# Gate projection moved from the projection stage into the first steps of the recurrence

### What does this kernel compute?

```python
h = rms_norm(x, norm_pre[l]) * (1.0 + scale) + shift
u = h @ w_in[l]                                   # (4096 x 1024) @ (1024 x 3720)
q, k, v, f_logit, z_rwkv, p_pool, g = jnp.split(u, IN_IDX, axis=-1)   # g: the last 1024 columns
y_fox = fox_attention(q, k, v, f_logit, ...)
y_rwkv = rwkv7_time_mix(z_rwkv, ...)
y_pool = multiscale_pool(p_pool, ...)
y = jnp.concatenate([y_fox, y_rwkv, y_pool], axis=-1) * jax.nn.silu(g)
x = x + gate * rms_norm(y @ w_out[l], norm_post[l])
```

### What does the change do?

The eight g jobs leave project. Their weights (the last 1024 columns of w_in) are loaded in prepare as float32 into m.wo, the space that later holds w_out, and are split into float16 pieces in place (m.woh, m.wol) beside the first eight jobs of block 1 in project. One of the two float16 pieces of each of the two h buffers changes place so that the own block's h survives project: its two pieces lie in m.y. In recur, eight gate_product calls run on TensorE in steps -5 to -1, in two PSUM banks (chain_banks) that the recurrence also uses; ScalarE takes the sigmoid, VectorE multiplies, and SyncE stores. w_out is then loaded from step 0 on, two tiles a step. In project, the pooled jobs now come last, and the own block's halo work is placed at earlier jobs. Several tiles become single instead of double (sq, squares).

```diff
@@ hymba_layer
+        m.y = ctx.enter_context(nc.sbuf_tensor("y", [P, BT // P, DM], F32))
+        m.wo = ctx.enter_context(nc.sbuf_tensor("wo", [P, KT + 1, DM], F32))
+        m.rinv = ctx.enter_context(nc.sbuf_tensor("rinv", [P, KT], F32))
+        pieces = m.wo[:, 0:KT, :].bitcast(F16)
+        m.woh, m.wol = pieces[:, :, 0:DM], pieces[:, :, DM:2 * DM]
-            m.wh = weights.enter_context(nc.sbuf_tensor("wh", [P, KT, D_IN], F16))
-            m.wl = weights.enter_context(nc.sbuf_tensor("wl", [P, KT, D_IN], F16))
+            m.wh = weights.enter_context(nc.sbuf_tensor("wh", [P, KT, G_COL], F16))
+            m.wl = weights.enter_context(nc.sbuf_tensor("wl", [P, KT, G_COL], F16))
@@ prepare
-                    sp.dma_start(wst[:, k % WS, :], a.w_in[0, k * P:(k + 1) * P, :]).then_inc(w_in[k % WS], 16)
+                    sp.dma_start(wst[k % WS], a.w_in[0, k * P:(k + 1) * P, 0:G_COL]).then_inc(w_in[k % WS], 16)
+                    sp.dma_start(m.wo[:, k + 1, :], a.w_in[0, k * P:(k + 1) * P, G_COL:]).then_inc(w_in[k % WS], 16)
@@ project
-        gates = [(OWN, "g", (t, j)) for t in range(4) for j in range(2)]
-        jobs += [(OWN, "q", n) for n in range(4)] + gates[0:5] + [(OWN, "p", n) for n in POOL_GROUPS_Z] + \
-            [(OWN, "r", n) for n in R_GROUPS] + gates[5:8]
+        jobs += [(OWN, "q", n) for n in range(4)] + [(OWN, "r", n) for n in R_GROUPS] + [(OWN, "p", n) for n in POOL_GROUPS_Z]
-        HALO_SQUARE, HALO_SUM, HALO_N, HALO_MM = 0, 6, 7, 9
+        HALO_SUM, HALO_N, HALO_MM = 2, 3, 5
-        sq = sb("sq", [P, 2, BT])
+        sq = sb("sq", [P, BT])
-        squares = [sig[:], pb[:, 0:BT]]
+        squares = [pb[:, 0:BT]]
...
+        def gate_weights_of(n):
+
+            return n - PER_BLOCK if PER_BLOCK <= n < PER_BLOCK + KT else None
...
+                    if (k := gate_weights_of(n)) is not None:
+                        if k:
+                            act.wait_ge(g_lo, k)
+                        nc.scalar.activation(m.woh[:, k, :], m.wo[:, k + 1, :], ACT.Copy, scale=m.rinv[:, k:k + 1]).then_inc(g_hi, 1)
...
+                    if (k := gate_weights_of(n)) is not None:
+                        dve.wait_ge(g_hi, k + 1)
+                        nc.vector.scalar_tensor_tensor(m.wol[:, k, :], m.wo[:, k + 1, :], m.rinv[:, k:k + 1], m.woh[:, k, :],
+                                                       ALU.mult, ALU.subtract).then_inc(g_lo, 1)
@@ recur
+        late = sb("late", [P, DM])
+        gated = [sb(f"gated{j}", [P, 512])[:] for j in range(2)]
+        GATE_JOBS = {(-5, "end"): (0, 1), (-4, "scores"): (2,), (-4, "end"): (3,), (-3, "scores"): (4,), (-3, "end"): (5,),
+                     (-2, "scores"): (6,), (-1, "end"): (7,)}
+        GATE_BANK = (1, 0, 1, 0, 1, 0, 0, 1)
+        GATED_AT = {-4: (0, 1), -3: (2, 3), -2: (4, 5), -1: (6,)}
@@ recur, sync, in the loop over the steps
-                    k = n + 2
-                    if 0 <= k < KT:
-                        if k >= 1:
-                            sp.wait_ge(w_in, 16 * k)
-                        sp.dma_start(m.wo[:, k + 1, :], a.w_out[0, k * P:(k + 1) * P, :]).then_inc(w_in, 16)
+                    for j in GATED_AT.get(n, (7,) if n == 0 else ()):
+                        sp.wait_ge(g_ready, j + 1)
+                        sp.dma_start(m.G[j // 2 * P:(j // 2 + 1) * P, j % 2 * 512:(j % 2 + 1) * 512], gated[j % 2]).then_inc(g_sent[j % 2], 16)
+                    if n == 0:
+                        sp.dma_start(m.wo[:, 0, :], a.norm_post[0:1, :].partition_broadcast(P)).then_inc(post_in, 16)
+                    if 0 <= n < KT // 2:
+                        for k in (2 * n, 2 * n + 1):
+                            if k >= 1:
+                                sp.wait_ge(w_in, 16 * k)
+                            sp.dma_start(m.wo[:, k + 1, :], a.w_out[0, k * P:(k + 1) * P, :]).then_inc(w_in, 16)
@@ recur, scalar
+                def gate_sigmoid(j):
+
+                    act.wait_ge(g_mm, j + 1)
+                    if j >= 2:
+                        act.wait_ge(g_sent[j % 2], 16 * (j // 2))
+                    activate(gated[j % 2], chain_banks[:, GATE_BANK[j], :], ACT.Sigmoid, scale=m.sc[:, 2:3]).then_inc(g_sig, 1)
...
                     if own(n - 2):
                         deviation_log(n - 2)
+                    for j in GATED_AT.get(n, ()):
+                        gate_sigmoid(j)
...
+                    if n == -1:
+                        gate_sigmoid(7)
@@ recur, tensor
+                def gate_product(j):
+
+                    t, c0, own_h = j // 2, j % 2 * 512, own_tokens(m)
+                    if j == 1:
+                        pe.wait_ge(cum_done, 1)
+                    if j == 7:
+                        pe.wait_ge(rows_made, 1)
+                    users = [i for i in range(j) if GATE_BANK[i] == GATE_BANK[j]]
+                    if users:
+                        pe.wait_ge(g_ready, users[-1] + 1)
+                    w = (m.woh, m.wol)
+                    for k in range(KT):
+                        for c, (l, r) in enumerate(((0, 0), (0, 1), (1, 0))):
+                            g = mm(chain_banks[:, GATE_BANK[j], :], own_h[l][:, k, t * P:(t + 1) * P], w[r][:, k, c0:c0 + 512],
+                                   start=(k == 0 and c == 0), stop=(k == KT - 1 and c == 2))
+                    g.then_inc(g_mm, 1)
...
                         pe.wait_ge(cum_done, 1)
+                        pe.wait_ge(g_ready, 5)
...
                         pe.wait_ge(rows_made, 1)
+                        pe.wait_ge(g_ready, 8)
...
                         b_scores(n + 3, 1)
+                    for j in GATE_JOBS.get((n, "scores"), ()):
+                        gate_product(j)
                     if there(n):
                         solve(n, 0)
...
                         turn(n + 1, 1)
+                    for j in GATE_JOBS.get((n, "end"), ()):
+                        gate_product(j)
@@ recur, vector
-                chain(nc.vector.memset(bank_s, 0.0))
+                def gate_times_sigmoid(j):
+
+                    dve.wait_ge(g_sig, j + 1)
+                    stt(gated[j % 2], chain_banks[:, GATE_BANK[j], :], m.sc[:, 2:3], gated[j % 2], ALU.mult, ALU.mult).then_inc(g_ready, 1)
+
                 for n in STEPS:
+                    for j in GATED_AT.get(n, ()):
+                        gate_times_sigmoid(j)
+                    if n == -1:
+                        dve.wait_ge(g_ready, 7)
+                        chain(nc.vector.memset(bank_s, 0.0))
...
+                    if n == -1:
+                        gate_times_sigmoid(7)
-                    if 0 <= n + 1 < KT:
-                        w_maximum(n + 1)
+                    if 1 <= n < 1 + KT // 2:
+                        w_maximum(2 * n - 2)
+                        w_maximum(2 * n - 1)
```

More of the change, by code:

```diff
@@ L100, in column, with own_tokens @@
     return v.rearrange("(p o) -> p o", o=1)
+def own_tokens(m):
+    halves = m.y[:].rearrange("p s c -> p (s c)").bitcast(F16).rearrange("p (l k t) -> p l k t", l=2, k=KT)
+    return halves[:, 0], halves[:, 1]
 def x_tiles(a, seq, j):
@@ L170, in prepare @@
         X_TILE = KT - 3
-        wst = sb("wst", [P, WS, D_IN])
+        wst = [m.y[:].rearrange("p s c -> p (s c)")[:, 0:G_COL]] + [sb(f"wst{j}", [P, G_COL])[:] for j in range(1, WS)]
         rowt = m.gate[:, 0:P]
@@ L177, in prepare @@
         total = m.gate[:, BT:2 * BT]
-        squares = [m.wl[:, KT - 1, 2 * j * BT:2 * (j + 1) * BT].bitcast(F32) for j in range(3)]
+        squares = [m.wl[:, KT - 1, 2 * j * BT:2 * (j + 1) * BT].bitcast(F32) for j in range(2)]
         rowmax = sb("rowmax", [P, KT])
-        rinv = sb("rinv", [P, KT])
+        gatemax = sb("gatemax", [P, KT])
+        rinv = m.rinv
         gcol = sb("gcol", [P, KT])
@@ L262, in _ @@
                     act.wait_ge(w_max, k + 1)
-                    nc.scalar.activation(m.wh[:, k, :], wst[:, k % WS, :], ACT.Copy,
+                    nc.scalar.activation(m.wh[:, k, :], wst[k % WS], ACT.Copy,
                                          scale=rinv[:, k:k + 1]).then_inc(w_hi, 1)
@@ L304, in row_scale @@
                 def row_scale(k):
-                    dve.wait_ge(w_in[k % WS], 16 * (k // WS + 1))
-                    chain(nc.vector.tensor_reduce(rowmax[:, k:k + 1], wst[:, k % WS, :], AX.X, ALU.max,
+                    dve.wait_ge(w_in[k % WS], 32 * (k // WS + 1))
+                    nc.vector.tensor_reduce(gatemax[:, k:k + 1], m.wo[:, k + 1, :], AX.X, ALU.max, apply_absolute_value=True)
+                    chain(nc.vector.tensor_reduce(rowmax[:, k:k + 1], wst[k % WS], AX.X, ALU.max,
                                                   apply_absolute_value=True))
+                    chain(nc.vector.tensor_tensor(rowmax[:, k:k + 1], rowmax[:, k:k + 1], gatemax[:, k:k + 1], ALU.max))
                     chain(nc.vector.tensor_scalar(rowmax[:, k:k + 1], rowmax[:, k:k + 1], 1e-20, 1.0 / TOP,
@@ L339, in _ @@
                     dve.wait_ge(w_hi, k + 1)
```

(69 more changed lines are left out.)

19 lines of the change are left out of this document (2 added, 17 removed).

### What does the profiler show before the change?

One profiled execution on the slowest core, in us unless ns is written; L12 is line 12 of the kernel. 1 busy time (PEld: TensorE's weight loads), 2 busy tenths in 40 slices (PEclk: granted clock), 3 DMA queues, 4 the chain that ended last, 5 costly groups with the idle time before them and its releaser, 6 DMA issues. The chain is left out here.

```text
span 1605.4 us, 26766 instructions; the slowest of 8 cores (1586.7 to 1605.4 us)
## 1 busy us (share of the span) xinstructions
PE 1410.4 (88%) x10231; PEld 979.8 (61%) x10231; DVE 1009.1 (63%) x1844; ACT 766.7 (48%) x1460; POOL 454.9 (28%) x568
## 2 busy tenths in 40 slices
PE   5787989999999999999963799999999957989967
PEld 5773546464646465665421688888888943666733
DVE  3687546465555555565234885789888627999732
ACT  2334333233333333334327474688786544767732
POOL 1011303031221303031233211213323013888812
PEclk9999999999999999999975595899999977999979
DMA  8951162515435351532132212222211108355021
GB/s 262 307 181 60 60 79 62 84 60 86 60 99 54 98 86 60 91 60 41 41 87 46 66 42 52 60 43 64 46 41 20 26 14 204 86 132 135 11 106 53
DMA packets 128502, 130.95 MB, mean 82 GB/s; under 512 B 79435, under 2 KB 105115, under 8 KB 123734
## 3 DMA queue, kind: packets, MB, share of 16 engines
q1 hardware_dynamic: 128151, 129.18, 33.8%
q0 software_dynamic: 224, 0.07, 0.2%
HBM read 93.21 MB, written 36.00 MB: 80 GB/s over the span
## 5 line engine op out<-in xcount | busy, mean ns | idle before, releaser
L556 PE MATMUL pmm<-hh,wh 128*128 128x512 f16 x640 | 244.9, 383 | 9.6 <-DVE hl L712 7.5
L556 PE MATMUL pmm<-hl,wh 128*128 128x512 f16 x640 | 244.5, 382 | 0.0
L556 PE MATMUL pmm<-hh,wl 128*128 128x512 f16 x640 | 244.3, 382 | 0.0
L729 DVE RECIPROCAL stdb<-stdb 128x512 f32<-128x512 f32 x36 | 120.6, 3349 | 115.3 <-ACT stdb L672 115.3
L2213 ACT ACTIVATE p<-psc,xb,sc 128x512 f32<-128x512 f32 (+1 forms) x176 | 128.2, 740 | 68.2 <-PE psc L2270 65.5
L828 POOL CAST stage<-qn 128x512 f16<-128x512 f32 x36 | 21.9, 609 | 465.5 <-DVE qn L735 465.5
L2191 POOL TENSOR_TENSOR plo<-p 128x512 f16<-128x512 f32 (+1 forms) x132 | 138.1, 1071 | 19.9 <-ACT p L2213 19.8
L556 PEld LDWEIGHTS pmm<-hh,wh 128*128 128x128 f16 x640 | 63.1, 99 | 91.2 <-issue 15.1
L556 PEld LDWEIGHTS pmm<-hl,wh 128*128 128x128 f16 x640 | 63.1, 99 | 83.2 <-issue 13.9
L556 PEld LDWEIGHTS pmm<-hh,wl 128*128 128x128 f16 x640 | 63.1, 99 | 77.0 <-issue 2.6
L280 PE MATMUL pcol<-ccol,adaw 128*128 128x1 f32 x384 | 82.8, 352 | 22.8 <-DMA adaw<-in_ada_w 22.8
(11 more groups left out here) (385 smaller groups left out, 3594.3 us busy)
## 6 DMA issues: line engine op xcount, KB each, us to landing
xt<-in_x SPq DMA_DIRECT2D x36, 512.0 KB, 8.6
wst<-in_w_in SPq DMA_DIRECT2D x8, 1860.0 KB
adaw<-in_ada_w SPq DMA_DIRECT2D x8, 1536.0 KB
scratch_z<-stage SPq DMA_DIRECT2D x42, 256.0 KB, 2.6
scratch_v<-vst SPq DMA_DIRECT2D x32, 260.0 KB, 8.9
v<-scratch_v SPq DMA_DIRECT2D x8, 1040.0 KB
scratch_k<-stage SPq DMA_DIRECT2D x32, 256.0 KB, 2.4
zf<-scratch_z SPq DMA_DIRECT2D x16, 256.0 KB, 2.6
```

The source lines that it names most:

```text
L556: mm = nc.tensor.matmul(out, lhs(l, k), rhs(r, k), start=(k == 0 and c == 0), stop=(k == KT - 1 and c == 2))
L729: nc.vector.reciprocal(stdb[:], stdb[:]).then_inc(qk_rec, 1)
```

### How long did it take before?

| | before |
|---|---|
| median of 3 runs | 1600.83 us (1598.04 to 1622.38) |
| profiled execution, its own time | 1607.12 us |
| span of its slowest core | 1605.4 us (cores: 1586.7 to 1605.4) |
| granted TensorE clock, mean by core | 0.927 to 0.940 |
| busy on the slowest core: TensorE matmul / VectorE / ScalarE / GpSimd | 88% / 63% / 48% / 28% |
| last matmul of project, first of recur | start at 821.5 us, 834.8 us |

### What did the forecast say?

TensorE was taken to bound the projection, busy 708 of 740 us. The terms -41.5 + 25 + 5 + 3 + 9 - 1 - 10 - 13 gave -22 us; with a little off for the clock, 1582 us, range 1560 to 1612.

### Faster or slower?

The kernel now needs 1.4% more time.

The changed kernel takes 1628.88 us (median of 4 runs, 1628.17 to 1633.16), the kernel before 1608.28 us (median of 4): slower by 1.4%, ratio 1.0138 with a 95% interval of [1.0095, 1.0181]. The ratio is taken over executions outside a slower state of the chip, in which one die's cores get a lower clock, so it is not the quotient of the two medians.

What follows compares the result with a forecast made beforehand.

Steps and rivals of the forecast that it cites:

- The delay by jobs placed at a step's end, before the next logits: Early recurrence steps: 11 us for jobs 0 and 1, 4 us each for jobs 3 and 5, 6 for job 7: 25 us.
- The clock: TensorE in recur: added work keeps the clock up, giving back 10 us in the early steps and 13 us from 900 to 930 us.
- the dense stretch behind them: TensorE from 900 to 930 us: 164 matmuls at clock 0.52, against 299 at 1.00 in the next 30 us; could give back 13 us.
- ScalarE's and VectorE's share: Recurrence: the eight sigmoids and products add 5 us to the chain of ScalarE and VectorE.
- Project: Projection on TensorE: eight gate jobs of 5.2 us leave the path, -41.5 us; the halo's chain comes nearer its use, +3 us.
- the preparation: Before project: the preparation loses about 1 us.
- The tail of the pooled jobs: End of project: pooled groups now last, GpSimd's part of one, over 6 us, no longer covered: +9 us.
- The other side: Early steps: half clock, 10.4 us per gate job, nothing given back, shared-bank waits bind three engines: about 1622 us; no separate chance.

Runs made afterwards that it cites:

- the first four experiments: Changed kernel with one eighth of the gate matmuls; gate stores first; jobs 3 and 5 behind the scores; pooled jobs earlier: ratios 1.0029, 1.0071, 1.0106, 1.0104 to the kernel before.

### Why was the prediction wrong?

The prediction summed to a gain of 22 us and, with a little taken off for a clock that may fall again later, gave 1582 us, against 1600.83 us on record then. The kernel got slower, from 1608.28 to 1628.88 us.

**Main cause.** The gate jobs cost more in the first steps of the recurrence than their departure from project gave. Without any gate work in recur, the time from recur's first matmul to step 0 was 89.1 us (89.3 before the change), and step 0 began 23.0 us sooner than before. With the gate jobs in place that time was 118.4 us: they take 29.3 us. Net, step 0 begins 7.6 us later. With only the 192 matmuls of the gate jobs, and no sigmoid, multiplication, store or wait for a bank, it was 108.1 us, so the matmuls alone take 19.0 us, and those hand-overs add 10.3 us on top. With all the hand-overs and one eighth of the matmuls it was 108.1 us too, so the two overlap by about 8.7 us, and the split of the 29.3 us depends on which is counted first.

Point by point:

- *The delay by jobs placed at a step's end, before the next logits, forecast 25 us: near.* With the gate matmuls only, on core 1, the logits of the three steps came 8.1, 6.0 and 6.4 us later behind their head means, and the part with the last gate job grew by 7.8: 28.3 us. The first two jobs together cost less than the 11 us forecast, the others more than 4, 4 and 6. (Core 1's whole stretch grew by 22.1 us, 3 more than the mean core's.)
- *The clock, forecast to give back 10 us in the early steps and 13 us in the dense stretch behind them: this step failed most.* The granted clock of the first 70 us did rise, to 0.84, against 0.58 in the stretch of the same kind before, but with the gate matmuls only this gave at most 2.1 us in each of three steps, 6.3 us together, and 4.2 us in the changed kernel: TensorE still waits there for tiles of ScalarE. The stretch that was to give 13 us gave nothing. It follows after TensorE has waited 8.3 us for a squared tile and 8.3 us for the transposes, and its clock was 0.54 for 39 us, as before. The work was added ahead of a gap, not in it. That the gap is what kept the clock low is not shown by an experiment: no kernel was run without it. With the gate matmuls only, the two waits were 6.23 and 1.87 us and the clock behind them still 0.50.
- *ScalarE's and VectorE's share, forecast 5 us: 10.3 us on top of the matmuls.* The forecast left out what the order of work in the engines' queues costs: the store of one gate job stood in SyncE's queue behind that of the decay rows (3.16 us of waiting on ScalarE, and putting the gate stores first took the wait at the inverse from 8.27 to 5.13 us), and, with one eighth of the matmuls, transposes waited 4.72 us for a bank that a gate job had used.
- *Project, forecast -41.5 + 3 us, and -1 us for the preparation: -30.1 us, and 0.5 us more.* TensorE's wait for the halo (the 16 tokens ahead of each own tile) grew from 2.29 to 6.94 us. Project had 15.4 us at half clock on the mean core instead of 10.2. In block 1, where ScalarE and VectorE now split the gate weights, two new distances of 1.6 and 1.8 us stand between the starts of neighbouring matmuls that are else 0.2 us apart. By these figures I estimate 4.7 + 2.6 + 3.0 us, 10.3 of the 11.4 us by which project gave less than 41.5; the rest was not traced.
- *The tail of the pooled jobs, forecast +9 us: +8.0 us.* With one other job of project, 5.2 us, placed behind them, the tail was 4.8 us shorter. Right.
- *The other side, named as 1622 us, with the clock at half through the early steps, 10.4 us for each gate job, and waits for the two shared banks:* the time came near it, but mostly not by that mechanism. The gate jobs ran mostly at full clock (5.35 us for one, 10.93 us for the first two together). The waits for shared banks did occur, 4.72 us at the transposes named above.

Windows of core 1 of the changed kernel, for the gaps and for the inverse behind them (stretch, length, busy time of PE, PEld, DVE, ACT, POOL, granted clock, DMA share, GB/s):

```profile
859.00:870.00 11.00, 2.73 (x8) 0.97 (x8) 9.63 (x17) 3.71 (x9) 4.33 (x6) 0.71 0.26 52
870.00:911.00 41.00, 30.11 (x154) 25.28 (x153) 21.41 (x54) 17.96 (x37) 6.67 (x9) 0.50 0.17 46
```

TensorE is busy for 2.73 of 11 us, and behind that the clock is at its lower level, 1.2 GHz, for 41 us. The Trainium skill's page "TensorE: Matmul & The Clock Gate", section "HAM oscillation — how this bites in real kernels", says that a stall between bursts of matmuls makes the next burst start cold. By that, the trace agrees.

**What the 7.6 us do not explain.** In the profiled executions the slowest core before and the slowest after are 21.1 us apart. Of the 13.5 us beyond the mean shift, 8.6 lie in the steps (376.0 to 384.6 us), with 72.7 us at half clock instead of 55.8; 3.4 lie in project, where this core gained less than the mean, and 2.0 behind the steps. Over the 64 cores profiled here, the steps take 353 us plus 0.415 us for each us at half clock, with no core further off than 3.4 us. The cores of the kernel before lie 1.4 us below that line on average and those of the changed kernel 0.4 us above, so the steps' own work is nearly as before. The kernel's time is that of the slowest of eight cores, so one long stretch at half clock sets it: three of eight cores had one of 51 us in their steps after the change, and three before.

Over whole executions, the mean span of a core was 1589.9 us before (21 executions taken beside the first four experiments) and 1606.0 after (4), and the slowest core lay above that mean by 13.4 and by 22.0 us. So the growth of the time has two parts: the mean core's, and a wider distance from it to the slowest. The second is more than the luck of four executions. The four kernels that keep all the hand-overs and differ in one thing each (one eighth of the matmuls, the gate stores issued first, two gate jobs moved into waits, the pooled jobs one place earlier) had 17.0 to 20.8 us (33 executions); with the gate matmuls only it was 11.8 us (8), as before the change (11.7 over 11 executions beside it). The two comparable executions without any gate work, with 17 and 39 us, do not fit this. Why the slowest core lies further off stays open: the time at half clock in the profiled steps was 46.8 us after against 41.8 before, and it varied from 33 to 61 us over the six variants without an order that the edits explain.

### What carries over to other kernels?

Idle time of an engine in a pipeline's fill is free for foreign work only where that work stands in front of a wait and is no longer than it; in front of an operation on which the other engines' chain hangs, it costs about its full length. One gate job moved from such a place into a wait that already held another saved 7.2 us there, and 4.1 us came back because the two together were longer than the wait. Count besides the work its hand-overs: each sigmoid, multiplication, store and shared bank takes a place in a queue that runs in order, and here the hand-overs, with one eighth of the matmuls, cost 19 us although TensorE had been busy there for only 26.6 of 80 us. And price a hoped-for clock gain at the chain's bound, not at the matmuls' lengths. Do not count it for a stretch that is separated from the added work by a wait: here it did not come.

### What did the runs show of the hardware?

The clock of TensorE can fall after a very short pause and then stay down. Timeline of the changed kernel, core 2, a product in a later step, and then the same product of the same step on core 1:

```profile
1156.03 0.34 PE L1699 MATMUL chain_banks<-U,bkt 128*64 128x64 f32 x4 [1.34 <-ACT U L1462]
...
1134.64 0.34 PE L1699 MATMUL chain_banks<-U,bkt 128*64 128x64 f32 x4 [1.34 <-ACT U L1462]
```

Windows of 51 us behind it, core 2 first and then core 1 (stretch, length, busy time of PE, PEld, DVE, ACT, POOL, granted clock, DMA share, GB/s):

```profile
1158.00:1209.00 51.00, 50.74 (x280) 43.96 (x278) 25.70 (x72) 27.75 (x60) 9.54 (x13) 0.50 0.12 29
...
1136.00:1187.00 51.00, 48.94 (x471) 41.67 (x469) 44.12 (x109) 42.74 (x93) 16.47 (x21) 0.97 0.19 43
```

Both cores waited 1.34 us for the same tile, and on both the clock fell behind it. On core 2 it stayed at 0.50 for 51 us, with TensorE busy for 50.74 of them, and 280 matmuls were done; on core 1 it came back within a few us, its mean over 51 us was 0.97, and 471 were done. The steps took 384.6 us on core 2 and 361.0 on core 1, 23.6 us apart in one execution of one program. Three of the eight cores met this long stretch. So the pause alone does not decide how long the clock stays down; what does is not shown.
